# Modulation units in the expert loops: the products go from VectorE to ScalarE, the sums to GpSimd

## The chip, the cores and the metric

One core of a Trainium2 chip runs one program that computes two transformer blocks in float32. The metric is the device time of one execution in microseconds. The kernel before takes 4205.49 us (median of three runs, 4202.04 to 4213.82).

## The reference, cut to what matters

The first block has two layers. Each layer takes six modulation rows from a conditioning vector, mixes four attention branches, and then applies an expert feed-forward with 16384 single-neuron experts:

```python
c_act = jax.nn.silu(c)
for l in range(DEPTH):
    mod = c_act @ ada_w[l] + ada_b[l]          # 1024 -> 6 * 1024
    ...
    y = peer_ffn(u, peer_wq[l], peer_keys[l], peer_u[l], peer_v[l])
    x = layer_norm(DN_ALPHA * x + g_ffn[:, None, :] * y, ln2_g[l], ln2_b[l])
```

The second block also needs `silu(c_2) @ ada_w_2[i] + ada_b_2[i]` for its two layers. None of these rows depends on the tokens, so they can be computed at any time before their use. The expert layer is a dense pass here: for each of 128 groups of 128 experts, `hidden = U_n^T x`, gelu, a multiplication by a gate table, and `y += w_n^T V_n`.

## The kernel before, in words

The expert layer of each of the two first layers ends in the stage `experts` (L1494). It passes over 128 groups ("steps") of experts. A step n loads 512 KB of `peer_u` and 512 KB of `peer_v` into rings of two slots. To keep float32 precision every operand of a matmul is split in two parts: ScalarE writes the high part (`write_hi`, L122), VectorE subtracts it from the value to get the low part (`write_lo`, L125), and TensorE makes three products (L130 to L132). A group of u weights is split in two halves (`experts_u_hi`, `experts_u_lo`), a group of v weights in two column halves c0 and c1.

The order on each engine is written out by hand. In step n:

- ScalarE: the two high halves of u(n), then the "tail" of step n-1: gelu of hidden(n-1), high part of v(n-1) c0, high part of the gated weights, high part of v(n-1) c1.
- VectorE: the two low halves of u(n), then the tail of n-1: gating (L1630), low part of v c0, low part of the gated weights, low part of v c1.
- TensorE: hidden(n+1), which needs the low half h0 of u(n+1) to start, then add_up(n), which needs the low parts of the gated weights and of v(n).
- SyncE issues the loads of step n, u first and v after it, each when the low part of the group two steps back has been written (`u_split`, `v_split`).

Six steps make a round, counted u = 0 to 5. Spread over the rounds are "units" of the modulation of later layers (`SpreadModulation`): one unit is 512 columns of one modulation row, 1024 weights deep. Its weights come in four chunks q of 512 KB (two slices of 128x512, k = 2q and 2q+1) into a buffer of two slots. In steps u = 0 to 3, ahead of u(n), SyncE issues chunk q = u (L333); for q = 2 and 3 it first waits on `added` until the slot's last chunk has been summed (L331 to L333):

```python
        elif q >= 2:
            sync.wait_ge(self.added, unit * KD + (2 * q - 1))
```

So u(n) and v(n) stand behind this wait on SyncE's queue. In the same steps, behind its tail, VectorE adds the chunk (L344): two instructions `acc = w * silu + acc`. In step u = 4 TensorE sums `acc` over the partitions (L350), in step u = 5 ScalarE copies the row out and stores it (L355). The first stage runs 20 units, the second 18. GpSimd has no instruction in the stage. The gpsimd work that the prediction uses as rows is elsewhere: adds of a mask in the attention stage (L820) and products with a mask in the delta-rule stage (L1968, L1970).

Of the kernel before, what the change touches and what calls it, by code (L numbers as in the profile page):

```python
# [9 lines left out]
ACT = mybir.ActivationFunctionType  # L10
ALU = mybir.AluOpType
# [6 lines left out]
KD = D // P  # L18
# [18 lines left out]
class Chain:  # L37


    def __init__(self, engine, sem, base=0):  # L40
        self.engine, self.sem, self.base, self.n = engine, sem, base, 0
# [254 lines left out]
class SpreadModulation:  # L296
# [5 lines left out]
    def __init__(self, s, silu, ada_w, ada_b, mods, row):  # L302
        self.silu, self.ada_w, self.ada_b, self.mods = silu, ada_w, ada_b, mods
        self.w = s.sb("mod_w", [P, 2, 2, self.CW])
        self.bias = s.sb("mod_bias", [P, self.CW])
        self.acc = s.sb("mod_acc", [P, self.CW])
        self.ones = s.sb("mod_ones", [P, 1])
        self.row = row
        self.ps = s.ps("mod_ps", [P, self.CW])
        self.w_in = [s.sem("mod_w_in0"), s.sem("mod_w_in1")]  # L310
        self.ready, self.added, self.summed = s.sem("mod_ready"), s.sem("mod_added"), s.sem("mod_summed")
        self.bias_in, self.row_done, self.stored = s.sem("mod_bias_in"), s.sem("mod_row_done"), s.sem("mod_stored")

    def begin_vector(self, dve):
# [17 lines left out]
            sync.wait_ge(self.added, unit * KD + (2 * q - 1))  # L332
        sync.dma_start(self.w[:, q % 2], rows_first(self.ada_w[m])[:, 2 * q:2 * q + 2, at]).then_inc(self.w_in[q % 2], 16)  # L333

    def add(self, dve, unit, m, q):
        if q == 0:
            dve.wait_ge(self.bias_in, unit * 16 + 16)
            dve.wait_ge(self.summed, unit + 1)
        dve.wait_ge(self.w_in[q % 2], unit * 32 + 16 * (q // 2 + 1))
        for v in range(2):  # L340
            k = 2 * q + v
            if k:
                dve.wait_ge(self.added, unit * KD + (k + 1))
            dve.scalar_tensor_tensor(out=self.acc[:], in0=self.w[:, q % 2, v], scalar=self.silu[:, m // 2, k:k + 1],  # L344
                                     in1=self.acc[:] if k else self.bias[:], op0=ALU.mult, op1=ALU.add).then_inc(self.added, 1)

    def sum(self, pe, unit):
        pe.wait_ge(self.added, unit * KD + (KD + 1))
# [1145 lines left out]
def experts(nc, name, uP, table, pre, pre_v, y, slotT, silu, ada, mods, spread):  # L1494
# [6 lines left out]
    with stage(nc, name) as s:  # L1501
# [7 lines left out]
        work = SpreadModulation(s, silu, *ada, mods, slotT[0:1, 0:2].rearrange("p a t -> p (a t)"))  # L1509
# [25 lines left out]
        with nc.Block() as block:  # L1535
            @block.sync
            def _(sync):
                def loads(n, u, loads, unit, m, col):
                    if m is not None and u < 4:
                        work.load(sync, unit, m, col, u)  # L1540
                    sync.wait_ge(u_split, n * 2 + (2 - 2 * RING))
                    pre.load(sync, n, u % RING, pre.sources)
                    sync.wait_ge(v_split, n * 2 + (2 - 2 * RING))
                    pre_v.load(sync, n, u % RING, pre_v.sources)
                rounds(sync, loads)
                for u in range(ROUND):
                    loads(NKEYS - ROUND + u, u, None, None, None, None)

            @block.tensor
            def _(pe):  # L1550
                def hidden(n, u):
                    pe.wait_ge(gelu_done, n + 1)
                    for h in range(2):
                        pe.wait_ge(u_split, n * 2 + (h + 1))
                        for k in range(HK):
                            kk = h * HK + k
                            mm = split_matmul(pe, ps_h[:, u % 2, 0:T], up[h], (ALL, k), uP, (ALL, kk), kk == 0, kk == KD - 1)
                        mm.then_inc(u_used, 1)

                def add_up(n, u, start=False, stop=False):  # L1560
                    pe.wait_ge(w_split, n + 1)
                    for c in range(2):
                        pe.wait_ge(v_split, n * 2 + (c + 1))
                        for b in range(TB):
                            mm = split_matmul(pe, y[:, b, c * 512:(c + 1) * 512], wp[u % 2], (ALL, slice(b * P, (b + 1) * P)),
                                              vp[c], ALL, start, stop, skip=True)
                        mm.then_inc(v_used, 1)

                def step(n, u, loads, unit, m, col):
                    last = isinstance(n, int) and n == NKEYS - 1  # L1570
                    if m is not None and u == 4:
                        work.sum(pe, unit)
                    if not last:
                        hidden(n + 1, u + 1)
                    add_up(n, u, start=isinstance(n, int) and n == 0, stop=last)

                hidden(0, 0)
                each(pe, step)

            @block.scalar  # L1580
            def _(act):
                def step(n, u, loads, unit, m, col):
                    act.wait_ge(pre.loaded[u % RING], loads * 16)
                    for h in range(2):
                        act.wait_ge(u_used, n * 2 + (h + 1))
                        up[h].write_hi(act, ALL, pre.tiles[u % RING][0][:, h * HK:(h + 1) * HK]).then_inc(u_hi, 1)

                    if not (isinstance(n, int) and n == 0):
                        tail(n - 1, (u - 1) % RING, loads if u % RING else loads - 1)
                    if m is not None and u == 5:  # L1590
                        work.keep(act, unit, m, col)

                def tail(n, u, loads):
                    act.wait_ge(u_used, n * 2 + 4)
                    if not (isinstance(n, int) and n == 0):
                        act.wait_ge(gated, n)
                    act.activation(hid[:], ps_h[:, u % 2, 0:T], ACT.Gelu).then_inc(gelu_done, 1)
                    act.wait_ge(pre_v.loaded[u], loads * 16)
                    for c in range(2):
                        act.wait_ge(v_used, n * 2 + (c + 1))  # L1600
                        vp[c].write_hi(act, ALL, pre_v.tiles[u][0][:, c * 512:(c + 1) * 512]).then_inc(v_hi, 1)
                        if c == 0:
                            act.wait_ge(gated, n + 1)
                            wp[u % 2].write_hi(act, ALL, wgt[:]).then_inc(w_hi, 1)

                act.sem_inc(u_used, 2)
                act.sem_inc(v_used, 2)
                act.sem_inc(gelu_done, 2)
                work.begin_act(act)
                each(act, step)  # L1610
                tail(NKEYS - 1, RING - 1, NKEYS // RING)
                act.wait_ge(work.stored, units * 16 + 16)

            @block.vector
            def _(dve):
                def step(n, u, loads, unit, m, col):
                    dve.wait_ge(pre.loaded[u % RING], loads * 16)
                    for h in range(2):
                        dve.wait_ge(u_hi, n * 2 + (h + 1))
                        up[h].write_lo(dve, ALL, pre.tiles[u % RING][0][:, h * HK:(h + 1) * HK]).then_inc(u_split, 1)  # L1620
                    if not (isinstance(n, int) and n == 0):
                        tail(n - 1, (u - 1) % RING, loads if u % RING else loads - 1)
                    if m is not None and u < 4:
                        work.add(dve, unit, m, u)

                def tail(n, u, loads):
                    dve.wait_ge(gelu_done, n + 3)
                    if not (isinstance(n, int) and n == 0):
                        dve.wait_ge(w_split, n)
                    dve.tensor_tensor(wgt[:], hid[:], table[:, bass.ds(n, 1), :].rearrange("p a t -> p (a t)"),  # L1630
                                      ALU.mult).then_inc(gated, 1)
                    dve.wait_ge(pre_v.loaded[u], loads * 16)
                    for c in range(2):
                        dve.wait_ge(v_hi, n * 2 + (c + 1))
                        vp[c].write_lo(dve, ALL, pre_v.tiles[u][0][:, c * 512:(c + 1) * 512]).then_inc(v_split, 1)
                        if c == 0:
                            dve.wait_ge(w_hi, n + 1)
                            wp[u % 2].write_lo(dve, ALL, wgt[:]).then_inc(w_split, 1)

                work.begin_vector(dve)  # L1640
                each(dve, step)
                tail(NKEYS - 1, RING - 1, NKEYS // RING)


def residual_norm(nc, name, x, y, gate_row, g_row, b_row):
# [1090 lines left out]
```

## Time and profile before

| what | us |
|---|---|
| median of the runs (lowest, highest) | 4205.49 (4202.04, 4213.82) |
| the profiled execution | 4216.05 |
| its span | 4214.2 |
| first and last gating (L1630) in the two expert stages | 800.4 and 3043.7 |
| first and last add of the modulation units (L344) | 806.4 and 2929.5 |

The profile is one execution, with times in microseconds from the start of its span. A timeline row reads: start, duration, engine, line, operation, what is written and read, count; in brackets the idle time ahead of it and what ended that. PE is TensorE's matmul, PEld its weight load, SPq the DMA issues of SyncE's queue. Busy time of TensorE counts pipelined matmuls, so it says that there is no gap, not that the array is at its peak.

### The profile page before, as it was taken

How to read it: one execution, taken by the hardware profiler on the slowest of the kernel's cores; microseconds unless marked ns; L12 is line 12 of the kernel's file. 1: busy time of each engine (PE TensorE's matmuls, PEld its weight loads, DVE VectorE, ACT ScalarE, POOL GpSimd, SP SyncE). 2: the span in 40 equal slices, each digit the busy share in tenths (PEclk: the TensorE clock that was granted, in tenths of full speed). 3: DMA queues.
4: the chain of work that ended last, by engine and by line, in shares of the span. 5: the costliest groups of instructions: out<-in, count | busy, mean ns of one | idle time of the engine just before them, and what ended most of it. 6: DMA issues, size and time to landing. Idle time of an engine off the chain costs nothing. (4 is left out here: it accounts for less than half of the span.)

```text
span 4214.2 us, 63746 instructions
## 1 busy us (share of the span) xinstructions
PE 3442.5 (82%) x20020; PEld 3000.8 (71%) x20020; DVE 2648.5 (63%) x5102; ACT 1800.5 (43%) x3292; POOL 81.7 (2%) x66
## 2 busy tenths in 40 slices
PE   4877863899999969779727999999964689795698
PEld 3766753788888869567626888888853689684597
DVE  6754569777777764554698777777544366444465
ACT  2343314755555534333218555555512244343253
POOL 0010000000000000100000000000001100000000
PEclk8988986999999989889869999999976989897799
DMA  6514420377777744135201767676431053551143
GB/s 235 178 28 152 142 91 20 105 239 239 239 240 241 238 157 147 54 110 177 98 20 36 239 237 240 235 239 232 166 103 70 6 194 140 170 189 46 71 160 120
DMA packets 262228, 636.60 MB, mean 151 GB/s; under 512 B 38902, under 2 KB 78338, under 8 KB 255964
## 3 DMA queue, kind: packets, MB, share of 16 engines
q1 hardware_dynamic: 262032, 635.03, 44.2%
q8 instruction: 62, 1.02, 0.1%
q14 instruction: 58, 0.48, 0.0%
q10 hardware_dynamic: 76, 0.08, 0.0%
HBM read 633.89 MB, written 1.15 MB: 151 GB/s over the span
## 5 line engine op out<-in xcount | busy, mean ns | idle before, releaser
L130 PE MATMUL experts_ps_h<-uP_hi,experts_u_hi 128*128 128x256 f32 x2048 | 587.1, 287 | 13.1 <-DVE experts_u_lo L125 12.9
L131 PE MATMUL experts_ps_h<-uP_lo,experts_u_hi 128*128 128x256 f32 x2048 | 581.2, 284 | 0.0
L132 PE MATMUL experts_ps_h<-uP_hi,experts_u_lo 128*128 128x256 f32 x2048 | 581.2, 284 | 0.0
L125 DVE TENSOR_TENSOR experts_u_lo<-u_w,experts_u_hi 128x512 fp32r<-128x512 f32 x512 | 339.4, 689 | 320.7 <-ACT experts_u_hi L122 317.0
L122 ACT ACTIVATE experts_u_hi<-u_w 128x512 fp32r<-128x512 f32 x512 | 310.6, 629 | 501.3 <-DMA u_w<-in_peer_u 396.0
L130 PEld LDWEIGHTS experts_ps_h<-uP_hi,experts_u_hi 128*128 128x128 f32 x2048 | 393.6, 192 | 63.0 <-issue 40.6
L125 DVE TENSOR_TENSOR experts_v_lo<-v_w,experts_v_hi 128x512 fp32r<-128x512 f32 x512 | 353.8, 691 | 102.3 <-ACT experts_v_hi L122 93.7
L130 PE MATMUL expert_y<-experts_v_hi,experts_w_hi 128*128 128x512 f32 x1024 | 402.1, 393 | 3.0 <-DVE experts_w_lo L125 3.0
L131 PE MATMUL expert_y<-experts_v_lo,experts_w_hi 128*128 128x512 f32 x1024 | 401.5, 392 | 0.0
L131 PEld LDWEIGHTS experts_ps_h<-uP_lo,experts_u_hi 128*128 128x128 f32 x2048 | 393.9, 192 | 7.3
L132 PE MATMUL expert_y<-experts_v_hi,experts_w_lo 128*128 128x512 f32 x1024 | 398.3, 389 | 0.0
L132 PEld LDWEIGHTS experts_ps_h<-uP_hi,experts_u_lo 128*128 128x128 f32 x2048 | 393.8, 192 | 0.0
L122 ACT ACTIVATE experts_v_hi<-v_w 128x512 fp32r<-128x512 f32 x512 | 321.4, 628 | 140.3 <-PE expert_y L132 140.3
L132 PEld LDWEIGHTS expert_y<-experts_v_hi,experts_w_lo 128*128 128x128 f32 x1024 | 192.3, 188 | 42.1
L130 PEld LDWEIGHTS expert_y<-experts_v_hi,experts_w_hi 128*128 128x128 f32 x1024 | 193.3, 189 | 37.6 <-DVE experts_w_lo L125 4.2
L131 PEld LDWEIGHTS expert_y<-experts_v_lo,experts_w_hi 128*128 128x128 f32 x1024 | 193.3, 189 | 30.3
L130 PE MATMUL ffn_ps_u<-uP_hi,ffn_up_hi 128*128 128x256 f32 x704 | 201.6, 286 | 4.0 <-DVE ffn_up_lo L125 4.0
L344 DVE SCALAR_TENSOR_TENSOR experts_mod_acc<-experts_mod_w,silu,experts_mod_acc 128x512 f32<-128x512 f32 x266 | 199.2, 749 | 5.4
L131 PE MATMUL ffn_ps_u<-uP_lo,ffn_up_hi 128*128 128x256 f32 x704 | 200.9, 285 | 0.0
L132 PE MATMUL ffn_ps_u<-uP_hi,ffn_up_lo 128*128 128x256 f32 x704 | 200.7, 285 | 0.0
L125 DVE TENSOR_TENSOR merge_piece_lo<-merge_w_w,merge_piece_hi 128x2048 fp32r<-128x2048 f32 x48 | 109.7, 2292 | 141.6 <-ACT merge_piece_hi L122 140.4
L1462 PE MATMUL gates_ps<-gates_row,gates_col 128*128 128x128 f32 x1024 | 148.1, 289 | 56.7 <-DVE gates_col L1448 31.4
(507 smaller groups left out, 7413.7 us busy)
## 6 DMA issues: line engine op xcount, KB each, us to landing
u_w<-in_peer_u SPq DMA_DIRECT2D x256, 512.0 KB, 5.1
v_w<-in_peer_v SPq DMA_DIRECT2D x256, 512.0 KB, 3.8
experts_mod_w<-in_ada_w_all SPq DMA_DIRECT2D x152, 512.0 KB, 4.8
up_w<-in_ffn_w_up SPq DMA_DIRECT2D x44, 1024.0 KB, 6.0
od_in_w<-in_od_w_in SPq DMA_DIRECT2D x36, 1024.0 KB, 5.1
in_w<-in_w_in SPq DMA_DIRECT2D x48, 752.0 KB, 4.5
merge_w_w<-in_w_gate SPq DMA_DIRECT2D x32, 1024.0 KB, 5.0
down_w<-in_ffn_w_down SPq DMA_DIRECT2D x44, 512.0 KB, 3.8
```

What stands on the lines that cost most here:

```text
L122: return act.activation(self.hi[at], value, ACT.Copy)
L125: return dve.tensor_tensor(self.lo[at], value, self.hi[at].bitcast(F32), ALU.subtract)
L130: pe.matmul(out, left.hi[left_at], right.hi[right_at], start=start, stop=False, skip_group_check=skip)
L131: pe.matmul(out, left.hi[left_at], right.lo[right_at], start=False, stop=False, skip_group_check=skip)
L132: return pe.matmul(out, left.lo[left_at], right.hi[right_at], start=False, stop=stop, skip_group_check=skip)
L344: dve.scalar_tensor_tensor(out=self.acc[:], in0=self.w[:, q % 2, v], scalar=self.silu[:, m // 2, k:k + 1], in1=self.acc[:] if k else self. ...
L1462: mm = pe.matmul(ps[:, u, v], col[:, u, v], row[:, u, v], start=True, stop=True)
```

## The change

ScalarE multiplies each slice in place by its `silu` column (new `weigh`, behind the tail in steps 0 to 3), and GpSimd adds the products to `acc` with a tensor_tensor. VectorE's `add` goes away, and with it its two memsets at the start of the stage, which GpSimd now does. SyncE and TensorE keep their instructions; `added` is now counted by GpSimd.

```diff
+    def weigh(self, act, unit, m, q):
+        act.wait_ge(self.w_in[q % 2], unit * 32 + 16 * (q // 2 + 1))
         for v in range(2):
             k = 2 * q + v
+            act.activation(self.w[:, q % 2, v], self.w[:, q % 2, v], ACT.Copy,
+                           scale=self.silu[:, m // 2, k:k + 1]).then_inc(self.weighed, 1)
+
+    def add(self, pool, unit, q):
+        if q == 0:
+            pool.wait_ge(self.bias_in, unit * 16 + 16)
+            pool.wait_ge(self.summed, unit + 1)
+        for v in range(2):
+            k = 2 * q + v
+            pool.wait_ge(self.weighed, unit * KD + (k + 1))
             if k:
-                dve.wait_ge(self.added, unit * KD + (k + 1))
-            dve.scalar_tensor_tensor(out=self.acc[:], in0=self.w[:, q % 2, v], scalar=self.silu[:, m // 2, k:k + 1],
-                                     in1=self.acc[:] if k else self.bias[:], op0=ALU.mult, op1=ALU.add).then_inc(self.added, 1)
+                pool.wait_ge(self.added, unit * KD + (k + 1))
+            pool.tensor_tensor(self.acc[:], self.w[:, q % 2, v], self.acc[:] if k else self.bias[:], ALU.add).then_inc(self.added, 1)
...
                     if not (isinstance(n, int) and n == 0):
                         tail(n - 1, (u - 1) % RING, loads if u % RING else loads - 1)
+                    if m is not None and u < 4:
+                        work.weigh(act, unit, m, u)
...
-                    if m is not None and u < 4:
-                        work.add(dve, unit, m, u)
...
+            @block.gpsimd
+            def _(pool):
+                def modulation(n, u, loads, unit, m, col):
+                    if m is not None and u < 4:
+                        work.add(pool, unit, u)
+                work.begin_vector(pool)
+                rounds(pool, modulation)
```

## Rows read from the trace of the kernel before

**Rows 1.** Busy time by stretch: 100 us inside the first expert stage.

```profile
core 0: us, PE busy (x) PEld busy (x) DVE busy (x) ACT busy (x) POOL busy (x), PEclk, DMA share, GB/s
1000.00:1100.00 100.00, 100.00 (x629) 88.24 (x628) 73.60 (x128) 53.98 (x107) 0.00 (x0) 1.00 0.71 240
```

**Rows 2.** Waits, 800 to 1460 us (first stage): us in total, times, longest.

```profile
ACT experts_u_hi L122 <- DMA u_w<-in_peer_u: 191.8, 99, 4.0
...
PEld experts_ps_h L130 <- DVE experts_u_lo L125: 5.9, 9, 0.9
```

**Rows 3.** Waits, 2300 to 3100 us (second stage).

```profile
PEld experts_ps_h L130 <- DVE experts_u_lo L125: 8.3, 13, 1.3
```

**Rows 4.** The operation that goes away: a page group, and the tile's first slices.

```profile
L344 DVE SCALAR_TENSOR_TENSOR experts_mod_acc<-experts_mod_w,silu,experts_mod_acc 128x512 f32<-128x512 f32 x266 | 199.2, 749 | 5.4
...
L344 DVE SCALAR_TENSOR_TENSOR experts_mod_acc<-experts_mod_w,silu,experts_mod_bias x38: 743/746/748, 806.4 to 2911.3; 128x512 f32<-128x512 f32 x38
```

**Rows 5.** Page group: ScalarE's copy of 128x512 from SBUF.

```profile
L122 ACT ACTIVATE experts_v_hi<-v_w 128x512 fp32r<-128x512 f32 x512 | 321.4, 628 | 140.3 <-PE expert_y L132 140.3
```

**Rows 6.** GpSimd, groups by line: a two-operand add of 128x512.

```profile
L820 POOL TENSOR_TENSOR attend_nat_bias<-attend_nat_bias,attend_nat_mask 128x512 f32<-128x512 f32 x16 | 20.3, 1268 | 1.3
```

**Rows 7.** Timeline of GpSimd in the delta-rule stage.

```profile
3238.55 3.30 POOL L1968 TENSOR_TENSOR delta_CT<-delta_LT,delta_mask 128x1024 f32<-128x1024 f32 x1 [1472.34 <-ACT delta_L L1990]
3241.82 2.78 POOL L1970 TENSOR_TENSOR delta_C<-delta_L,delta_mask 128x1024 f32<-128x1024 f32 x1
...
3254.24 2.35 POOL L1970 TENSOR_TENSOR delta_C<-delta_L,delta_mask 128x1024 f32<-128x1024 f32 x1
```

**Rows 8.** Timeline of VectorE in the same stretch.

```profile
3237.83 0.69 DVE L2032 TENSOR_TENSOR delta_kdec<-delta_ktok,delta_kds 128x512 f32<-128x512 f32 x1
...
3239.57 2.83 DVE L2034 TENSOR_TENSOR delta_ktok<-delta_ktok,delta_begc 128x512 f32<-128x512 f32 x1
3242.43 2.71 DVE L2035 TENSOR_TENSOR delta_qg<-delta_qg,qkT 128x512 f32<-128x512 f32 x1
```

**Rows 9.** Timeline of TensorE's weight loads: the starts of hidden(2) and hidden(3).

```profile
1063.01 0.19 PEld L130 LDWEIGHTS experts_ps_h<-uP_hi,experts_u_hi 128*128 128x128 f32 x1
...
1068.63 0.19 PEld L130 LDWEIGHTS experts_ps_h<-uP_hi,experts_u_hi 128*128 128x128 f32 x1
```

**Rows 10.** Timeline of VectorE in that round: add of chunk 0, split of u(2), tail, split of u(3).

```profile
1054.25 0.75 DVE L344 SCALAR_TENSOR_TENSOR experts_mod_acc<-experts_mod_w,silu,experts_mod_acc 128x512 f32<-128x512 f32 x1
...
1061.81 1.29 DVE L125 TENSOR_TENSOR experts_u_lo<-u_w,experts_u_hi 128x512 fp32r<-128x512 f32 x2 [1.14 <-ACT experts_u_hi L122]
...
1064.45 0.69 DVE L125 TENSOR_TENSOR experts_v_lo<-v_w,experts_v_hi 128x512 fp32r<-128x512 f32 x1
...
1067.35 1.29 DVE L125 TENSOR_TENSOR experts_u_lo<-u_w,experts_u_hi 128x512 fp32r<-128x512 f32 x2 [0.76 <-ACT experts_u_hi L122]
```

**Rows 11.** Timeline of ScalarE in that round.

```profile
1052.19 0.63 ACT L122 ACTIVATE experts_v_hi<-v_w 128x512 fp32r<-128x512 f32 x1 [0.42 <-PE expert_y L132]
...
1061.14 1.15 ACT L122 ACTIVATE experts_u_hi<-u_w 128x512 fp32r<-128x512 f32 x2 [2.65 <-DMA u_w<-in_peer_u]
...
1066.68 1.16 ACT L122 ACTIVATE experts_u_hi<-u_w 128x512 fp32r<-128x512 f32 x2 [2.27 <-DMA u_w<-in_peer_u]
```

**Rows 12.** Timeline of SyncE's DMA issues: v(1), chunk 2, u(2), chunk 3, u(3).

```profile
1053.73 0.33 SPq L109 DMA_DIRECT2D v_w<-in_peer_v  x1
1055.17 0.38 SPq L333 DMA_DIRECT2D experts_mod_w<-in_ada_w_all  x1
1055.85 0.33 SPq L109 DMA_DIRECT2D u_w<-in_peer_u  x1
...
1060.83 0.38 SPq L333 DMA_DIRECT2D experts_mod_w<-in_ada_w_all  x1
1061.51 0.33 SPq L109 DMA_DIRECT2D u_w<-in_peer_u  x1
```

**Rows 13.** Page, DMA issues: KB each, median us from issue to landing.

```profile
v_w<-in_peer_v SPq DMA_DIRECT2D x256, 512.0 KB, 3.8
```

More of the change, by code:

```diff
@@ L311, in __init__ @@
         self.ready, self.added, self.summed = s.sem("mod_ready"), s.sem("mod_added"), s.sem("mod_summed")
+        self.weighed = s.sem("mod_weighed")
         self.bias_in, self.row_done, self.stored = s.sem("mod_bias_in"), s.sem("mod_row_done"), s.sem("mod_stored")
@@ L333, in load @@
         sync.dma_start(self.w[:, q % 2], rows_first(self.ada_w[m])[:, 2 * q:2 * q + 2, at]).then_inc(self.w_in[q % 2], 16)
[L335 to L339, printed above, removed]
+    def weigh(self, act, unit, m, q):
+        act.wait_ge(self.w_in[q % 2], unit * 32 + 16 * (q // 2 + 1))
         for v in range(2):
             k = 2 * q + v
+            act.activation(self.w[:, q % 2, v], self.w[:, q % 2, v], ACT.Copy,
[7 more added lines that the diff above has]
+            pool.wait_ge(self.weighed, unit * KD + (k + 1))
             if k:
-                dve.wait_ge(self.added, unit * KD + (k + 1))
-            dve.scalar_tensor_tensor(out=self.acc[:], in0=self.w[:, q % 2, v], scalar=self.silu[:, m // 2, k:k + 1],
-                                     in1=self.acc[:] if k else self.bias[:], op0=ALU.mult, op1=ALU.add).then_inc(self.added, 1)
+                pool.wait_ge(self.added, unit * KD + (k + 1))
+            pool.tensor_tensor(self.acc[:], self.w[:, q % 2, v], self.acc[:] if k else self.bias[:], ALU.add).then_inc(self.added, 1)
     def sum(self, pe, unit):
@@ L1638, in tail @@
                             wp[u % 2].write_lo(dve, ALL, wgt[:]).then_inc(w_split, 1)
-                work.begin_vector(dve)
                 each(dve, step)
                 tail(NKEYS - 1, RING - 1, NKEYS // RING)
+            @block.gpsimd
[5 more added lines that the diff above has]
+                rounds(pool, modulation)
 def residual_norm(nc, name, x, y, gate_row, g_row, b_row):
```

## The prediction

> **What bounds the kernel now.** I read the busy time by stretch first: in the first expert stage TensorE is busy 100.00 of 100 us at a granted clock of 1.00 (the 2.4 GHz level), VectorE 73.60, ScalarE 53.98, GpSimd 0 [rows 1]. The change takes work from an engine that is not the bound, so it can give back only what TensorE waits for that engine, and it can cost whatever it makes TensorE wait. The waits come next: TensorE waits for the low half of u 9 times in the first stage and 13 times in the second, 5.9 + 8.3 = 14.2 us in all [rows 2, 3]. That is the ceiling of any gain. The same view says who is late: ScalarE stands 191.8 us, 99 times, until a u load lands [rows 2], and VectorE splits u after that. So each step hangs on the load of u, and that load stands in SyncE's queue behind the modulation chunk and its wait on `added`. Third, the timelines of one round give the slack. VectorE starts u_lo(2) at 1061.81 and ends its first half at 1061.81 + 1.29/2 = 1062.46; TensorE takes it at 1063.01. For step 3 it is 1067.35 + 0.65 = 1068.00 against 1068.63 [rows 9, 10]. So u has 0.55 and 0.63 us of slack in a round without a wait, and none in the rounds that hold the 22 waits. TensorE's step is 1068.63 - 1063.01 = 5.62 us. 0.3% of this kernel, 12.6 us or 0.33 us for each of the 38 units, is about what a measurement can tell from no change.
>
> **Removed from VectorE.** 266 x 0.749 + 38 x 0.746 = 227.6 us [rows 4]. On the path it is worth about nothing: ahead of both u_lo rows VectorE idles, 1.14 and 0.76 us, and what ends that is ScalarE's high half, not an add [rows 10]. I credit 0 and keep 14.2 us as the far bound.
>
> **Added on ScalarE.** 304 products of 128x512 by 0.628 us [rows 5], 191 us. ScalarE's idle time ahead of u_hi(2) and u_hi(3), 2.65 and 2.27 us [rows 11], holds two products of together 1.2 us; if that cover went, u_hi would move by up to 1.2 us. Its new wait for the chunk costs nothing: behind it on ScalarE stands u_hi of the next step, whose load was issued later than the chunk on the same queue [rows 12]. No row has a product with a column operand; I bound it by 0.628 below and by VectorE's 0.749 with the same operand above [rows 4], and take 0.63 as it is the same engine and tile. The Trainium skill (ScalarE: Activation LUTs, section What ACT_TABLE_LOAD costs) says that each pointer operand of an ACTIVATE adds some 93 ns, which no row here isolates; by that the chain below would be 0.1 us longer, an estimate of 4 us over 38 units.
>
> **Added on GpSimd.** 304 adds by 1.268 us [rows 6], 385 us on an engine that is empty here. Two in a row with a 0.08 us wait between them take 2.62 us, where VectorE needed 1.50. The gap is what 1.3 us of idle time over 16 adds says [rows 6]; waits computed from loop registers may cost up to 0.1 us more each. GpSimd's two memsets come before the first step and cost nothing.
>
> **The lock.** GpSimd and VectorE do not run side by side on SBUF operands. In the delta-rule stage GpSimd's 128x1024 product takes 2.35 us alone, but 3.30 and 2.78 beside VectorE [rows 7], and VectorE's 128x512 product takes 0.69 alone, but 2.83 and 2.71 beside GpSimd [rows 8]. The times interlock: the VectorE instruction issued at 3239.57 ends at 3242.40, 0.55 us after GpSimd's ends at 3238.55 + 3.30 = 3241.85. So whoever comes second waits to the other's end, up to 1.27 us for an add here. All of VectorE's instructions in a step read two SBUF tiles.
>
> **The two together, in the round of the rows.**
> 1. VectorE's adds of chunk 0 end at 1054.25 + 0.75 = 1055.00, and SyncE issues chunk 2 0.17 us later and u(2) 0.68 us after that [rows 10, 12]. After the change the first product ends about 1052.82 + 0.5 = 1053.35 [rows 11], VectorE's tail lets go at about 1053.5 (1055.00 less two adds), and GpSimd's two adds end at 1056.1. Chunk 2 leaves at 1056.3, 1.1 us later. That is the upper bound of what u(2) loses; the lower is 0, if the transfers queue anyway.
> 2. Between the ends: v(1), issued at 1053.73, takes about 3.8 us [rows 12, 13], to 1057.5; chunk 2 and u(2) land by 1061.14, where ScalarE takes u(2) [rows 11], so 1.8 us each once the stream runs, and the first 2.0 us of a transfer are start-up. Chunk 2 issued at 1056.3 would start to move at 1058.3 in place of 1057.5. I take 0.8 us: u_hi(2) at 1061.94, u_lo(2) half done at 1063.26, TensorE 0.25 us late.
> 3. The tail of that step ends at 1064.45 + 0.69 = 1065.14 [rows 10], now 1065.94. GpSimd's next two adds follow, to 1068.56. Chunk 3 and u(3) have the same delay, so u(3) lands at 1067.5 to 1067.8 in place of 1066.68, and its high half is ready at 1068.2 to 1068.5: u_lo(3) meets the second add, waits for 1068.56, has its first half at 1069.2, and TensorE wanted it at 1068.63. Late by 0.6 us.
> 4. Steps 4 and 5 have no chunk behind them in SyncE's queue and the next round starts with its slack again. TensorE has nothing to make the 0.6 us up with. Its sum of the unit stands behind hidden(4) and add_up(3) in its order, a full 5.62 us after the start of hidden(4), so that wait stays free.
>
> In a round whose slack is used up the same delays count in full: 0.8 us of the load, and 0.3 us of the lock, since from u_hi(2) a step takes (1065.14 - 1061.14) + 2.62 + 0.65 = 7.27 us to the next u_lo half, which itself came 1.32 us after u_hi(2): 5.95 us against TensorE's 5.62. That is 1.1 where step 2 was the tight one; where only step 3 was, the pinned 0.6 to 1.1. I take 0.9. Sum: at most 22 of the 38 units hold a wait now, so 16 x 0.6 + 22 x 0.9 = 29.4 us. Against the profiled execution's 4216.05 that is 4245; that execution was 10.6 us above the median, so for the median 4205.5 + 29.4 = 4235.
>
> **The rivals.**
> *The cover holds (no change), 4205.* The loads of steps 0 to 3 run nearly back to back, so a chunk issued 1.1 us later could still find the queue busy, and the lock could fall into VectorE's idle time. For it: u_lo waits for ScalarE, not for VectorE, and the adds start just where VectorE idles. Against it: 22 waits show no slack in over half of the rounds. A chance of 0.19.
>
> *The waits go away (faster), 4191.* If what holds u back is VectorE's add at the tail's end (in SyncE's wait), and GpSimd answers no later than VectorE did, the 14.2 us go. It decides at a GpSimd pair of 1.50 us; the rows say 2.62. A chance of 0.04.
>
> *GpSimd and VectorE share one lane (slower by more), 4266.* If the lock is met in every step, a step lasts as long as both engines' work on it: four splits by 0.65, two small operations by about 0.4 and two adds, 2.6 + 0.8 + 2.62 = 6.0 us against 5.62. That is 0.4 x 4 steps x 38 = 61 us. The Trainium skill (SBUF — State Buffer, section Who interferes with whom) states the rule behind it: a VectorE instruction with two SBUF inputs and a GpSimd instruction that reads SBUF exclude each other for the whole instruction, and issue order decides who blocks. The rows of the delta-rule stage agree, with 2.83 us for 0.69. Against the 61 us: two of six steps have no adds, and some adds fall where VectorE idles anyway. A chance of 0.15.
>
> That the change does not do what it says would need the product to be written elsewhere or the add to run on VectorE; the diff names both engines, so I give it nothing.
>
> **How the numbers follow.** The forecast (0.6 to 0.9 us a unit) has 0.62, and with the heavier rival slower by over 0.3% has 0.77; no change 0.19; faster 0.04. The range goes down to 4204, the case of the cover that holds, and up to 4268: all bounds at their worst (1.1 us of load delay in each unit, 0.1 us for each of GpSimd's waits, 0.1 us for the column operand) give 16 x 0.9 + 22 x 1.4 + 38 x 0.3 = 57 us, 4262, and the one-lane rival 4266.
>
> **What would show it.** Right: TensorE's waits for experts_u_lo rise from 14.2 us to 40 or more, most in steps 2 and 3; GpSimd's adds show over 1.27 us in the mean and VectorE's splits over 0.69; SyncE's chunks 2 and 3 leave about a microsecond later behind the tail. Wrong: adds of 1.27 us with VectorE's 0.69 untouched (no lock here); chunks issued later but u landing at the same place in TensorE's step (the queue covers it); new waits of TensorE on the gated weights or on its sum of the unit, which I hold to be covered.

## The result, and the profile after

The changed kernel takes 4238.92 us (median of 4 runs, 4237.23 to 4241.45) against 4209.27 for the kernel before (4 runs): a ratio of 1.0073 [1.0055, 1.009], 29.65 us slower. The profiled execution took 4237.23 us, with a span of 4235.5.

From the page of the changed kernel: first the busy time of each engine, then groups by line (busy us and mean ns of one, then the idle time before and what ended it):

```profile
PE 3451.3 (81%) x20020; PEld 2992.9 (71%) x20020; DVE 2510.8 (59%) x4794; ACT 1969.8 (47%) x3596; POOL 491.9 (12%) x374
...
L125 DVE TENSOR_TENSOR experts_u_lo<-u_w,experts_u_hi 128x512 fp32r<-128x512 f32 x512 | 421.5, 853 | 536.9 <-ACT experts_u_hi L122 535.8
...
L353 POOL TENSOR_TENSOR experts_mod_acc<-experts_mod_w,experts_mod_acc 128x512 f32<-128x512 f32 x266 | 360.3, 1355 | 406.3 <-ACT experts_mod_w L341 384.4
...
L341 ACT ACTIVATE experts_mod_w<-experts_mod_w,silu 128x512 f32<-128x512 f32 x304 | 200.8, 708 | 0.0
```

The split of u on the page of the kernel before:

```profile
L125 DVE TENSOR_TENSOR experts_u_lo<-u_w,experts_u_hi 128x512 fp32r<-128x512 f32 x512 | 339.4, 689 | 320.7 <-ACT experts_u_hi L122 317.0
```

Two things are to be seen. A split of u on VectorE takes 853 ns where it took 689, at the same size, and GpSimd's add takes 1355 ns where the add of the attention stage took 1268 [rows 6]. And VectorE, freed of its 304 adds [rows 4], does not get to u earlier: it now idles 537 us ahead of the splits, for ScalarE's high half.

The busy time of the 100 us of [rows 1] in the changed kernel, same columns:

```profile
1000.00:1100.00 100.00, 97.79 (x606) 84.36 (x606) 61.93 (x102) 64.84 (x127) 28.18 (x21) 1.00 0.68 231
```

TensorE was never idle there before; it now stands 2.2 us of 100 at the same granted clock, 1.00 (the 2.4 GHz level), with 606 matmul records where there were 629. The waits of the changed kernel, 800 to 1460 us, then 2300 to 3100 us (total, times, longest), against [rows 2, 3]:

```profile
ACT experts_u_hi L122 <- DMA u_w<-in_peer_u: 125.9, 78, 4.1
PEld experts_ps_h L130 <- DVE experts_u_lo L125: 26.2, 39, 1.7
...
PEld experts_ps_h L130 <- DVE experts_u_lo L125: 21.6, 38, 1.4
```

TensorE waits for the low half of u 77 times and 47.8 us, where it waited 22 times and 14.2 us: 33.6 us more, about the 29.65 us by which the kernel is slower. For the low half of the gated weights it waits 1.1 and 2.1 us in the two stages, so no new wait of note has appeared there.

A round shows where this comes from. It is the same place in a unit as [rows 9 to 12]: SyncE's issues of v(1), chunk 2 and u(2), then v(2), chunk 3 and u(3), in the changed kernel's timeline:

```profile
1063.87 0.33 SPq L109 DMA_DIRECT2D v_w<-in_peer_v  x1
1066.82 0.38 SPq L334 DMA_DIRECT2D experts_mod_w<-in_ada_w_all  x1
1067.49 0.33 SPq L109 DMA_DIRECT2D u_w<-in_peer_u  x1
1069.40 0.33 SPq L109 DMA_DIRECT2D v_w<-in_peer_v  x1
1072.08 0.38 SPq L334 DMA_DIRECT2D experts_mod_w<-in_ada_w_all  x1
1072.76 0.33 SPq L109 DMA_DIRECT2D u_w<-in_peer_u  x1
```

GpSimd in that stretch, the adds of chunks 0, 1 and 2:

```profile
1063.66 1.30 POOL L353 TENSOR_TENSOR experts_mod_acc<-experts_mod_w,experts_mod_bias 128x512 f32<-128x512 f32 x1 [15.19 <-ACT experts_mod_w L341]
1065.10 1.54 POOL L353 TENSOR_TENSOR experts_mod_acc<-experts_mod_w,experts_mod_acc 128x512 f32<-128x512 f32 x1
1069.20 2.72 POOL L353 TENSOR_TENSOR experts_mod_acc<-experts_mod_w,experts_mod_acc 128x512 f32<-128x512 f32 x2 [2.55 <-ACT experts_mod_w L341]
1075.90 2.73 POOL L353 TENSOR_TENSOR experts_mod_acc<-experts_mod_w,experts_mod_acc 128x512 f32<-128x512 f32 x2 [3.99 <-ACT experts_mod_w L341]
```

VectorE's splits of u(2) and u(3):

```profile
1072.61 1.29 DVE L125 TENSOR_TENSOR experts_u_lo<-u_w,experts_u_hi 128x512 fp32r<-128x512 f32 x2 [3.38 <-ACT experts_u_hi L122]
...
1078.04 1.74 DVE L125 TENSOR_TENSOR experts_u_lo<-u_w,experts_u_hi 128x512 fp32r<-128x512 f32 x2 [2.10 <-ACT experts_u_hi L122]
```

TensorE's first weight loads of hidden(2) and hidden(3):

```profile
1073.35 0.19 PEld L130 LDWEIGHTS experts_ps_h<-uP_hi,experts_u_hi 128*128 128x128 f32 x1 [1.15 <-DVE experts_u_lo L125]
...
1079.23 0.19 PEld L130 LDWEIGHTS experts_ps_h<-uP_hi,experts_u_hi 128*128 128x128 f32 x1 [0.41 <-DVE experts_u_lo L125]
```

The second add of chunk 0 ends at 1065.10 + 1.54 = 1066.64, and chunk 2 leaves 0.18 us later: 2.95 us after v(1), where it was 1.44 [rows 12]. u(2) follows it, so hidden(2) waits 1.15 us. In the next step VectorE's two splits take 1.74 us in place of 1.29, for GpSimd's adds run until 1075.90 + 2.73 = 1078.63, and hidden(3) comes 1079.23 - 1073.35 = 5.88 us after hidden(2), where it was 5.62 [rows 9]. The same two steps carry most of the loss. Over the 38 units the step from hidden(1) to hidden(2) grew by 14.5 us in all and the one from hidden(2) to hidden(3) by 6.7, of 26.2 us in the six steps of the round (from the starts of the first matmul, L130 on PE, in the timelines; from the first weight loads it is 21.8 and 4.0 of the same 26.2).

### The profile page after: what moved, and what is told of

Read it like the earlier page. It is cut to its first block and busy times, and to the rows that moved or that the text cites. A ratio compares the mean times of both kernels' runs of the same rounds, so it can differ in the third digit from the quotient of the medians.

```text
span 4235.5 us, 64442 instructions
## 1 busy us (share of the span) xinstructions
PE 3451.3 (81%) x20020; PEld 2992.9 (71%) x20020; DVE 2510.8 (59%) x4794; ACT 1969.8 (47%) x3596; POOL 491.9 (12%) x374
## 3 DMA queue, kind: packets, MB, share of 16 engines
HBM read 633.89 MB, written 1.15 MB: 150 GB/s over the span
## 5 line engine op out<-in xcount | busy, mean ns | idle before, releaser
L125 DVE TENSOR_TENSOR experts_u_lo<-u_w,experts_u_hi 128x512 fp32r<-128x512 f32 x512 | 421.5, 853 | 536.9 <-ACT experts_u_hi L122 535.8
L130 PE MATMUL experts_ps_h<-uP_hi,experts_u_hi 128*128 128x256 f32 x2048 | 592.9, 290 | 24.6 <-DVE experts_u_lo L125 24.3
L130 PEld LDWEIGHTS experts_ps_h<-uP_hi,experts_u_hi 128*128 128x128 f32 x2048 | 393.1, 192 | 95.6 <-DVE experts_u_lo L125 49.9
L353 POOL TENSOR_TENSOR experts_mod_acc<-experts_mod_w,experts_mod_acc 128x512 f32<-128x512 f32 x266 | 360.3, 1355 | 406.3 <-ACT experts_mod_w L341 384.4
L130 PE MATMUL expert_y<-experts_v_hi,experts_w_hi 128*128 128x512 f32 x1024 | 402.1, 393 | 3.0 <-DVE experts_w_lo L125 3.0
L130 PEld LDWEIGHTS expert_y<-experts_v_hi,experts_w_hi 128*128 128x128 f32 x1024 | 193.3, 189 | 37.6 <-DVE experts_w_lo L125 4.2
L130 PE MATMUL ffn_ps_u<-uP_hi,ffn_up_hi 128*128 128x256 f32 x704 | 201.5, 286 | 3.8 <-DVE ffn_up_lo L125 3.8
L341 ACT ACTIVATE experts_mod_w<-experts_mod_w,silu 128x512 f32<-128x512 f32 x304 | 200.8, 708 | 0.0
```

What stands on the lines that cost most here:

```text
L125: return dve.tensor_tensor(self.lo[at], value, self.hi[at].bitcast(F32), ALU.subtract)
L130: pe.matmul(out, left.hi[left_at], right.hi[right_at], start=start, stop=False, skip_group_check=skip)
L341: act.activation(self.w[:, q % 2, v], self.w[:, q % 2, v], ACT.Copy, scale=self.silu[:, m // 2, k:k + 1]).then_inc(self.weighed, 1)
L353: pool.tensor_tensor(self.acc[:], self.w[:, q % 2, v], self.acc[:] if k else self.bias[:], ALU.add).then_inc(self.added, 1)
```

## The experiments

Two causes stand side by side in those rows. The first theory: the chunk is late, because SyncE's wait on `added` is answered later and u(n) stands behind it. The rival: the lock, GpSimd's adds holding up VectorE's splits. A second rival is the product on ScalarE, ahead of the high half of u. What changes the lateness is told by its "gate": the median time, over the 38 units, from the end of the tail's last low half on VectorE to the issue of chunk 2 and of chunk 3, worked out from the two engines' timelines. It is 1.62/1.62 us in the kernel before and 3.00/2.86 in the changed one.

### ScalarE's products alone

Against the changed kernel: VectorE adds, GpSimd is empty.

```diff
                         tail(n - 1, (u - 1) % RING, loads if u % RING else loads - 1)
+                    if m is not None and u < 4:
+                        work.add(dve, unit, u)
...
+                work.begin_vector(dve)
                 each(dve, step)
...
-            @block.gpsimd
-            def _(pool):
...
```

> ScalarE multiplies as in the changed kernel, but VectorE adds the products (128x512 tensor_tensor, about 0.69 us each); GpSimd has nothing to do in the stage. Theory A (the loss comes from GpSimd: its adds answer SyncE's wait late, and its lock stretches VectorE's split): VectorE's adds end about 2.0 us after the last high half of the tail, not later than in the kernel before, and there is no lock; TensorE's waits for the low half of u stay near 14 us and the time within 10 us of the kernel before, about 4210. Rival B (the two products of 1.32 us on ScalarE hold up u_hi, whoever adds): most of the loss stays, 4225 to 4239.

Measured: 4207.57 us (11 runs), ratio 0.9992 [0.9982, 1.0001], a gate of 1.58/1.58. Its page, and then its waits in the two stages:

```profile
L125 DVE TENSOR_TENSOR experts_u_lo<-u_w,experts_u_hi 128x512 fp32r<-128x512 f32 x512 | 340.2, 689 | 321.3 <-ACT experts_u_hi L122 319.3
```

```profile
PEld experts_ps_h L130 <- DVE experts_u_lo L125: 8.3, 13, 1.4
...
PEld experts_ps_h L130 <- DVE experts_u_lo L125: 6.1, 10, 1.1
```

The waits sum to 14.4 us, as before the change. The products on ScalarE, the same 708 ns each, cost nothing that these runs can tell: this rival falls. The loss comes with GpSimd.

### u ahead of the chunk on SyncE, in both kernels

The same exchange in each: SyncE issues u(n) before chunk n, so that only v(n) stands behind the wait.

```diff
-                    if m is not None and u < 4:
-                        work.load(sync, unit, m, col, u)
                     sync.wait_ge(u_split, n * 2 + (2 - 2 * RING))
                     pre.load(sync, n, u % RING, pre.sources)
+                    if m is not None and u < 4:
+                        work.load(sync, unit, m, col, u)
```

In the changed kernel:

> The changed kernel, but SyncE issues u(n) ahead of the modulation chunk, so u no longer stands behind the wait on added. Theory A splits the loss in two: the late load at step 2 (about 0.4 us a unit, 14 us) goes away, the lock (step 3 is pinned at 5.88 us against 5.62) stays, and may now show in further steps because u arrives early: 4210 to 4225. Rival C (the lock alone makes the loss, the late chunk is hidden by a busy DMA queue): no change, 4235 to 4240. Rival B (ScalarE's products): no change either.

In the kernel before:

> The kernel before with the same exchange of u(n) and the chunk on SyncE's queue. Theory A says that the 22 waits of TensorE for the low half of u in the kernel before come from the same gate: 14 us of waits fall below 5 and the time by 5 to 12 us, 4197 to 4204. Rival C (the DMA queue is busy anyway): same as before, 4205 to 4213.

Measured: changed kernel 4197.5 us (10 runs), 0.9976 [0.9966, 0.9985]; kernel before 4200.59 us (11 runs), 0.9976 [0.9967, 0.9985]. The page of the changed kernel with the exchange, and its waits of the first stage (the second stage has none of this kind in the list):

```profile
L125 DVE TENSOR_TENSOR experts_u_lo<-u_w,experts_u_hi 128x512 fp32r<-128x512 f32 x512 | 465.5, 913 | 422.2 <-ACT experts_u_hi L122 421.5
...
L353 POOL TENSOR_TENSOR experts_mod_acc<-experts_mod_w,experts_mod_acc 128x512 f32<-128x512 f32 x266 | 382.7, 1439 | 325.1 <-ACT experts_mod_w L341 303.2
```

```profile
PEld experts_ps_h L130 <- DVE experts_u_lo L125: 1.4, 2, 1.0
```

This is the clearest pair of the study. The lock is met more than in the changed kernel (splits of 913 ns, adds of 1439), and yet TensorE's waits fall from 47.8 to 1.4 us and the kernel is 41 us faster: with u early, a stretched split has time to spare. Over the 38 units the first weight load of hidden(2) or hidden(3) comes 2.03 us in the median after the first half of the split has ended; in the changed kernel it is 0.05 us, in the kernel before 0.46 and 0.06 (worked out from the timelines). The expectation missed: it held the lock to be a price of its own that stays, and gave 4210 to 4225. The kernel before, with the exchange, comes to the same ratio, and its 14.2 us of waits go to 0.2 us, all of it in the second stage:

```profile
PEld experts_ps_h L130 <- DVE experts_u_lo L125: 0.2, 1, 0.2
```

So freeing VectorE of 227.6 us of adds buys nothing that these runs can tell. The two are the fastest kernels here, 0.24% below the kernel before, and their intervals do not separate them.

### GpSimd's time without the lock

Each add becomes an add of one column and memsets of 511 and 440 columns, so that GpSimd is busy but reads almost nothing.

```diff
...
-            pool.tensor_tensor(self.acc[:], self.w[:, q % 2, v], self.acc[:] if k else self.bias[:], ALU.add).then_inc(self.added, 1)
+            pool.tensor_tensor(self.acc[:, 0:1], self.w[:, q % 2, v, 0:1], (self.acc if k else self.bias)[:, 0:1], ALU.add)
+            pool.memset(self.acc[:, 1:512], 0.0)
+            pool.memset(self.scratch[:], 0.0).then_inc(self.added, 1)
```

> The changed kernel with each of GpSimd's adds replaced by a one-column add and two memsets (511 and 440 columns): about as long, but it hardly reads SBUF; the sums of the modulation units are left out. Theory A: without reads there is no lock, VectorE's splits go back to 0.69 us in the mean and the 5.88 us of step 3 goes; the late chunk stays as long as GpSimd takes about 1.2 us for each stand-in: 4218 to 4230, with the waits of TensorE at step 2 remaining. Rival C (lock alone): 4205 to 4213. If a GpSimd instruction that only writes also locks VectorE out: as the changed kernel, 4235 to 4240.

Measured: 4214.44 us (10 runs), 1.0013 [1.0004, 1.0023]. VectorE's splits took 690 ns in the mean, so writes alone don't stretch them. The stand-ins were shorter than the adds, though: the gate is 2.39/2.38, not 3.00/2.86, so the run took away the lock and nearly half of the added lateness (0.61 of 1.38 us) together and does not tell which of them made the 30 us. What it does show is slack: a chunk 0.77 us late costs 6 us.

### The late chunk without the lock, in the kernel before

VectorE adds as before; for chunks 2 and 3 SyncE waits for GpSimd, which answers some time after VectorE has finished.

```diff
-            sync.wait_ge(self.added, unit * KD + (2 * q - 1))
+            sync.wait_ge(self.relayed, unit * 4 + q)
...
+    def relay(self, pool, unit, q):
+        pool.wait_ge(self.relayed, unit * 4 + (q + 1))
+        pool.wait_ge(self.added, unit * KD + (2 * q + 3))
+        pool.tensor_tensor(self.scratch[:, 0:1], self.scratch[:, 0:1], self.scratch[:, 0:1], ALU.add)
+        pool.memset(self.scratch[:, 1:440], 0.0).then_inc(self.half, 1)
...
```

> The kernel before, VectorE adding as ever, but SyncE's wait for chunks 2 and 3 goes over a relay on GpSimd (two memsets, nearly no reads) and is answered about 1.2 us later: chunk 2 leaves some 2.9 us after the tail's low half, as in the changed kernel (3.00), where the kernel before has 1.62. Nothing else changes and there is no lock. If the late chunk makes the loss by itself: 4225 to 4240. If it takes lock and late chunk together (the stand-in with 2.39 us and no lock lost only 6 us): 4212 to 4224.

Measured: 4243.16 us (6 runs), 1.0084 [1.0068, 1.01], a gate of 3.49/2.96, splits of 690 ns. SyncE's timeline in one round, and the waits of both stages:

```profile
1064.98 0.33 SPq L109 DMA_DIRECT2D v_w<-in_peer_v  x1
1068.41 0.38 SPq L335 DMA_DIRECT2D experts_mod_w<-in_ada_w_all  x1
1069.08 0.33 SPq L109 DMA_DIRECT2D u_w<-in_peer_u  x1
```

```profile
PEld experts_ps_h L130 <- DVE experts_u_lo L125: 29.4, 32, 2.2
...
PEld experts_ps_h L130 <- DVE experts_u_lo L125: 25.9, 30, 2.1
```

A late answer to SyncE's wait, with the splits at 690 ns, makes the kernel before 0.84% slower. The lateness is somewhat over the changed kernel's (chunk 2 by 0.5 us), and the loss is no smaller.

### Longer stand-ins

The stand-ins of the run with writes, lengthened by one more add of a column and a memset of 63 columns.

```diff
...
+            pool.memset(self.scratch[:], 0.0).then_inc(self.half, 1)
+            pool.wait_ge(self.half, unit * KD + (k + 1))
+            pool.tensor_tensor(self.acc[:, 0:1], self.w[:, q % 2, v, 0:1], self.acc[:, 0:1], ALU.add)
+            pool.memset(self.acc[:, 1:64], 0.0).then_inc(self.added, 1)
```

> As the run with GpSimd only writing, each stand-in lengthened by a second pair of a one-column add and a memset to about 1.4 us, so that the chunk leaves 2.9 to 3.1 us after the tail, as late as in the changed kernel, without the lock; the sums of the modulation units are left out. Late chunk alone: 4225 to 4240. Late chunk and lock together: 4212 to 4224. The difference to the changed kernel's 4239 is then the lock's share.

Measured: 4243.82 us (6 runs), 1.0091 [1.0074, 1.0107], a gate of 3.59/3.08, splits of 690 ns. Now the stand-ins overshot by half a microsecond, so this too is no match of the changed kernel. With the run before it, it says that about the same gate gives about the same loss, whether the work on the chunk is VectorE's or GpSimd's: 3.5/3.0 gives 35 us, 3.6/3.1 gives 36.

### The lock without the late chunk, in the kernel before

Behind VectorE's adds of each chunk GpSimd adds a scratch tile to itself twice; nobody waits for that.

```diff
+    def idle_adds(self, pool, unit, q):
+        pool.wait_ge(self.added, unit * KD + (2 * q + 3))
+        for v in range(2):
+            pool.wait_ge(self.spun, unit * KD + (2 * q + (v + 1)))
+            pool.tensor_tensor(self.scratch[:], self.scratch[:], self.scratch[:], ALU.add).then_inc(self.spun, 1)
...
```

> The kernel before with two GpSimd adds of 128x448 on a scratch tile behind VectorE's adds of each chunk; nobody waits for them, and the chunk leaves when it did before. The lock without the late chunk: VectorE's low half of u is stretched in many steps. If the lock costs wherever u has less slack than an add lasts: 4214 to 4226. If it costs only behind a late chunk: 4205 to 4212.

Measured: 4300.0 us (5 runs), 1.0213 [1.0195, 1.023], 92 us slower: both ranges missed. The gate is that of the kernel before, 1.62/1.62. The page, then GpSimd's and VectorE's timeline and TensorE's waiting weight load in one round:

```profile
L125 DVE TENSOR_TENSOR experts_u_lo<-u_w,experts_u_hi 128x512 fp32r<-128x512 f32 x512 | 462.1, 939 | 297.7 <-ACT experts_u_hi L122 296.6
```

```profile
1070.99 2.37 POOL L352 TENSOR_TENSOR experts_mod_scratch<-experts_mod_scratch 128x448 f32<-128x448 f32 x2 [3.51 <-DVE experts_mod_acc L345]
...
1064.66 2.03 DVE L125 TENSOR_TENSOR experts_u_lo<-u_w,experts_u_hi 128x512 fp32r<-128x512 f32 x2
1066.61 1.15 DVE L1637 TENSOR_TENSOR experts_wgt<-experts_hid,gate_table 128x256 f32<-128x256 f32 x1
...
1071.88 2.03 DVE L125 TENSOR_TENSOR experts_u_lo<-u_w,experts_u_hi 128x512 fp32r<-128x512 f32 x2 [0.97 <-ACT experts_u_hi L122]
...
1072.62 0.19 PEld L130 LDWEIGHTS experts_ps_h<-uP_hi,experts_u_hi 128*128 128x128 f32 x1 [0.82 <-DVE experts_u_lo L125]
```

TensorE's waits for the low half of u in the two windows come to 100.8 us, from 14.2 in the kernel before:

```profile
PEld experts_ps_h L130 <- DVE experts_u_lo L125: 50.1, 52, 1.9
...
PEld experts_ps_h L130 <- DVE experts_u_lo L125: 50.7, 53, 2.2
```

So the lock can cost three times the loss of the change. But the adds sit elsewhere here: VectorE does its own adds first, so GpSimd's start at 1070.99 and still run when u_lo comes at 1071.88. In the changed kernel they start behind the tail, at 1069.20, and for the most part they lie in VectorE's idle time ahead of u_lo. The run shows what the lock is worth in such a place, not what it costs in the changed kernel.

### The changed kernel's lateness without the lock, beside the changed kernel

Only the second stand-in of each chunk is lengthened, which brings the gate to 3.18/2.74, the nearest to the changed kernel's.

```diff
...
+            if v == 0:
+                pool.memset(self.scratch[:], 0.0).then_inc(self.added, 1)
+                continue
+            pool.memset(self.scratch[:], 0.0).then_inc(self.half, 1)
+            pool.wait_ge(self.half, unit * 4 + (q + 1))
...
```

> GpSimd only writing, with the second stand-in of each chunk alone lengthened, so that chunks 2 and 3 leave about 3.0 and 2.9 us after the tail, as in the changed kernel, with no lock; the sums of the modulation units are left out. Between the two runs with 2.39 us (4214) and 3.59 us (4244) a straight line gives 4229 to 4233. If the lock has a share of its own in the changed kernel's 4239 (step 3 pinned at 5.88 us), this run is 5 to 12 us below it; if the late chunk is all, they agree within 3 us.

And on the same chip the changed kernel again, without an edit:

> The changed kernel itself on the same chip, for the comparison: 4235 to 4242.

Measured: stand-ins 4241.62 us, 1.0068 [1.0056, 1.008]; changed kernel 4245.96 us, 1.0075 [1.006, 1.0091], with splits of 854 ns, waits of 29.1 + 26.6 = 55.7 us and a gate of 3.12/2.86 (6 runs each; 4 us above what was expected of the second). The stand-ins' page and waits:

```profile
L125 DVE TENSOR_TENSOR experts_u_lo<-u_w,experts_u_hi 128x512 fp32r<-128x512 f32 x512 | 339.6, 690 | 568.3 <-ACT experts_u_hi L122 566.8
```

```profile
PEld experts_ps_h L130 <- DVE experts_u_lo L125: 24.7, 29, 1.6
...
PEld experts_ps_h L130 <- DVE experts_u_lo L125: 23.4, 30, 1.7
```

At about the same gate the loss is the same within the intervals, with the lock (854 ns) and without it (690 ns). The two medians are 4.3 us apart, between the two answers that were announced (within 3 us, or 5 to 12), and the straight line's 4229 to 4233 was missed. In the profiled executions the six steps of the 38 units are together 29.2 us longer than before in the stand-ins, 26.2 and 33.4 us in the changed kernel's two.

The match is one of the gate alone. Without the lock the step from hidden(2) to hidden(3) takes 6.1 us in the mean, no less than with it (5.97), but u(3) comes by another way there: it is issued 1.02 us ahead of the first matmul of hidden(2) and takes 5.26 us to its high half, where the changed kernel's first profile has 0.50 and 4.73 (medians over the units). So this step does not show that the lock is free in the changed kernel. The kernels in which the chunk stands ahead of u, by their gate:

| kernel | gate, chunk 2 / chunk 3, us | split of u, ns | ratio |
|---|---|---|---|
| before | 1.62 / 1.62 | 689 | 1 |
| products on ScalarE, adds on VectorE | 1.58 / 1.58 | 689 | 0.9992 |
| short stand-ins | 2.39 / 2.38 | 690 | 1.0013 |
| changed, first runs | 3.00 / 2.86 | 853 | 1.0073 |
| changed, again | 3.12 / 2.86 | 854 | 1.0075 |
| matched stand-ins | 3.18 / 2.74 | 690 | 1.0068 |
| before, chunk late | 3.49 / 2.96 | 690 | 1.0084 |
| longer stand-ins | 3.59 / 3.08 | 690 | 1.0091 |
| before, idle adds on GpSimd | 1.62 / 1.62 | 939 | 1.0213 |

Without the lock, between 2.4 and 3.2 us (short and matched stand-ins), the loss rises from 6 to 30 us; the split's duration does not order the rows, save in the last one. What stays open is a share of the lock of some 10 us or less in the changed kernel, which the widths of the two intervals leave. The changed kernel's trace shows where it can lie: the first half of the split of u(3) takes 0.88 us in the mean in place of 0.69, and in all 38 units hidden(3) follows its end by less than 0.1 us. That is 0.19 x 38 = 7 us on a path without slack.

## Why the prediction was right, and where not

The forecast was 4235 us and "slower"; the result is 4238.92. A fourth run moved the median of the kernel before from 4205.49, on which the forecast stood, to 4209.27. The term of 29.4 us against 29.65 measured is nearer than its parts were; that it came so near is luck.

- **Removed from VectorE: right.** Credited with nothing, and worth nothing: with u ahead of the chunk both kernels come out at 0.9976.
- **The late chunk: right, and most of the loss.** SyncE was forecast to issue chunk 2 some 1.1 us later. It was 1.38 us by the gate (3.00 - 1.62). Of that 0.59 us is made up on the way: u(2) takes 4.74 us from issue to its high half, 5.33 before, presumably because the queue is emptier. By the median that is about the 0.8 us that was taken (worked out over 38 units, u_hi(2) starts 4.54 us after hidden(1), before 3.58: 0.96). The exchange on SyncE takes the loss away, and a late answer alone makes one as large.
- **The lock: the term that was sized too large.** The rows of it were read rightly: splits rose from 689 to 853 ns and the step to hidden(3) is 5.88 us in the round shown, where 5.95 was worked out. But the prediction *added* about 0.3 us a unit for it (0.6 - 0.25 where slack was left, 0.3 where none was), which is 16 x 0.35 + 22 x 0.3 = 12.2 us, beside 16 x 0.25 + 22 x 0.6 = 17.2 us for the load. The step to hidden(3), where the lock was to fall, stood at 5.76 and 5.84 us in the mean of the two stages already before the change and is now 5.97 and 5.98: 6.7 us in all. The step to hidden(2) gave 14.5 us and the other four 5.0, for which the prediction had nothing. The stretch of the split itself is 7 us, and the stand-ins without the lock lose as much within the intervals, so how much of the 30 us is the lock's own stays open below some 10 us.
- **The split into 16 and 22 units: right.** The 77 waits, about two for each of the 38 units, do not speak against it: the prediction had TensorE late at hidden(2) and again at hidden(3) in the rounds with slack as well. In the kernel before less than 0.1 us was left ahead of hidden(2) in 6 units and ahead of hidden(3) in 20, which is 22 different units (from the first weight loads). The cost of a unit came out at 26.2/38 = 0.69 us in the mean, between the 0.6 and 0.9 taken.
- **ScalarE's product: mis-sized, without a price.** It took 708 ns against 628 taken. The Trainium skill (ScalarE: Activation LUTs, section What ACT_TABLE_LOAD costs) has 93 ns for each pointer operand. The trace has 80, somewhat less. The run with products alone shows that they cost nothing.
- **GpSimd's adds: a little mis-sized.** An add that VectorE does not hold up took 1.29 us where 1.268 was taken. The mean of 1.355 comes from two of a unit's eight adds. The second of chunk 3 takes 1.56 us, but only the unit's sum and the next unit's chunk 0 wait for it. The second of chunk 0 takes 1.46 us in the mean (19 of the 38 are lengthened, as the one of 1.54 us above), and chunk 2 waits for it. So the lock has a share in the lateness itself, 0.16 us of chunk 2's gate. By the two runs without the lock, where 0.79 us of gate cost 24 us, that is some 5 us, an estimate.
- **The rivals.** "The cover holds" names a real slack of the wrong size: a gate of 2.39 costs 6 us, one of 3.00 costs 30. "The waits go away" was refuted by GpSimd's pair, 2.72 us against the 1.50 at which it decides. "One lane" was refuted for this kernel, as the adds mostly lie where VectorE idles; the scratch adds show that its price is real where they don't. The Trainium skill (SBUF — State Buffer, section Who interferes with whom) has the rule behind it, and the traces agree in both directions: splits of 853 to 939 ns beside GpSimd adds, 690 beside memsets, which read nothing.

## What to carry to other kernels

Look at what stands behind a wait on a DMA queue before you slow down the engine that answers it: here a load that TensorE needs stood behind a chunk that nobody needed soon, and putting the urgent load first was worth 41 us in the changed kernel and 8 to 10 us in the one before, more than the change of engines had cost. A longer instruction on a shared resource had no fixed price in these runs: splits of 913 ns cost nothing to be seen where u had 2 us to spare, and splits of 939 ns went with 92 us where it had none. So find the slack of the operand first, then the stretch.

## What the runs showed that was not expected

- GpSimd's 511- and 440-column memsets left VectorE's splits at 690 ns, while its 512-column adds raised them to 853.
- GpSimd adds that no engine waits for cost 92 us, as they still run when VectorE comes to u. A split pair behind them takes 2.03 us in place of 1.29, and a 128x256 product 1.15 us where it takes 0.41 in other steps of the same kernel.
- A lateness is paid for unevenly: without the lock the first 0.77 us at SyncE cost 6 us in all, the next 0.8 us some 24.
